# A decoder trunk in fp32: memory chunks in pairs per bank, a buffer for each square, and a first softmax of each pair left unscaled

## The chip, the cores and the metric

The kernel runs on one core of one Trainium2 chip. The metric is the time of one execution on the device in microseconds (us); the time of a kernel is the median of its runs. Beside these runs one execution was recorded by the hardware profiler, and all rows below come from it. Names: PE is the matrix engine (PEld its weight loads), DVE the vector engine, ACT the scalar engine, POOL the GpSimd engine, SP the engine that issues the loads of weights.

## The reference

Two layers on 512 tokens of width 1024. Each layer runs four sub-layers, and each of them is wrapped in two norms: x <- x + w * post_norm(f(pre_norm(x))).

```python
def rmsnorm(x, g):
    y = x32 * lax.rsqrt(jnp.mean(x32 * x32, axis=-1, keepdims=True) + RMS_EPS)
    return (y * g.astype(jnp.float32)).astype(x.dtype)

def diff_mixer(q, k, v, lam, subln, tab, lam_init):      # 4 heads, two softmaxes (e = 0, 1) each
    s = jnp.einsum('bthed,bshed->behts', qb, k) * scale + rel_bias(dist, tab)
    p = masked_softmax(s, dist >= 0)
    a = p[:, 0] - lam_full * p[:, 1]
    o = jnp.einsum('bhts,bshd->bthd', a, v)
    o = rmsnorm(o, subln) * (1.0 - lam_init)

def mem_xattn(h, m, wq, wkv, wo):                        # m: 256 memory tokens, 4 heads of 128
    q = (h @ wq).reshape(B, S, X_HEADS, X_DH)
    kv = (m @ wkv).reshape(B, m.shape[1], 2, X_HEADS, X_DH)
    ...

for i in range(DEPTH):
    x = x + 0.5 * rmsnorm(swiglu(rmsnorm(x, g_pre[0]), ...), g_post[0])
    x = x + rmsnorm(mixer(rmsnorm(x, g_pre[1]), ...), g_post[1])   # i = 0: sparse attentions; i = 1: latent + differential
    m = rmsnorm(mem, mem_norm[i])
    x = x + rmsnorm(mem_xattn(rmsnorm(x, g_pre[2]), m, ...), g_post[2])
    x = x + 0.5 * rmsnorm(swiglu(rmsnorm(x, g_pre[3]), ...), g_post[3])
```

## The kernel before, in words

Activations lie transposed in SBUF: 8 chunks of 128 features by 512 tokens. Every fp32 product is made of three matrix products of rounded parts: weights are split into `w_hi` and `w_lo`, activations into `h_hi` and `h_lo`, and `product` (lines 793 to 795) multiplies hi by hi, hi by lo and lo by hi. A weight tile of 128x1024 is a *unit*. It is loaded into one of 4 slots by SP, split by POOL (`w_hi` at line 642, then `w_lo` at line 644), and used by PE, which then counts `unit_done`. POOL splits unit u only after PE has finished unit u-4, the last user of the slot.

What PE makes of a unit is a *chunk* in one of 4 banks of PSUM. DVE or ACT copies it out and counts `chunk_out`, and PE waits for that before it writes the bank again.

A *seam* is the stretch between two sub-layers: the post norm of one, the sum into x, the pre norm of the next. The change touches the two **cross seams**, ahead of the two cross-attentions. There PE has two things to multiply. First come the 8 units of `xkv` (keys and values of the memory, 256 columns, 24 matmuls each), which `fill` in `out_projection` puts in three shares around the post norm's sums. Then come the 4 units of `xq` (queries, 512 columns, 8 tiles of three matmuls each). `pre_norm_by_halves` runs these in two halves: tiles 0 to 3 of all four units, then tiles 4 to 7. After the second half of the second unit PE sums the squares of x over the features (line 821), which waits for `pre_added`, and from these sums comes the scale of the queries.

Meanwhile DVE walks through the 8 chunks of x in `seam`: the sum into x (line 1767), the scaled next chunk (`scaled`, line 1760), the low part `h_lo` (line 1744), and a memory chunk out of its bank (`leave`, line 1839): one after each of chunks 0 to 2, all the rest after chunk 3. ACT makes `h_hi` (line 1339) and the square (line 1334) of every chunk in `pre_norm_parts`. The squares go to a ring of four buffers, so a square can wait for the add that frees its buffer. POOL adds the 7 squares to `sq_sum` (line 668, in `pre_norm`), but only after it has split the 4 units of `xq`, since `projection` has the splits first.

**Differential attention** (phase 2) takes 32 steps, two (e = 0 and 1) for each of 4 heads and 4 blocks of tokens. Per step PE makes the logits (line 1040), DVE adds the bias (line 1931), ACT takes exp and its row sum (line 1486). Three steps later DVE inverts the sum (`invert`, line 1941) and scales the probabilities (`scale`): for e = 0 line 1957; for e = 1 line 1949 puts lambda into the coefficient and line 1951 scales and adds the two. PE turns the result (line 1056, waiting for `scaled`) and multiplies it with the values (line 1073). Between these steps PE works off the remaining units of the odd projection (`OD_FILL`), which POOL splits.

## Time and profile before

| | before |
|---|---|
| median of 3 runs | 2281.11 us (2280.79 to 2283.26) |
| the profiled execution | 2285.34 us |
| its span, first to last instruction | 2283.3 us |
| PE busy | 2213.4 us (97%) |
| POOL busy | 1367.9 us (60%) |
| DVE busy | 1240.8 us (54%) |
| ACT busy | 544.7 us (24%) |
| mean granted clock of PE | 0.991 |

The profiled execution lies 4.2 us above the median of the runs, and 2.1 us above the highest of them; 2.0 us of it lie around the span. A row of a timeline gives the start of an instruction in us from the span's start, its duration, its shape, and in brackets how long its engine was idle before it and what ended that wait.

### The profile page before, as it was taken

The page shows a single profiled execution, that of the slowest core. Times are in us where ns is not written, and L with a number is a line of the kernel's source. Part 1 is how long each engine was busy: PE and PEld are TensorE (multiplying, and loading weights), DVE is VectorE, ACT ScalarE, POOL GpSimd, SP SyncE. Part 2 cuts the span into 40 slices and gives each one's busy share as a digit, 9 for nine tenths or more (in the row PEclk, how much of TensorE's full clock was granted, in tenths as well). Part 3 has the DMA queues.
Part 4 walks back from the last instruction along what each step waited for, and adds up shares of the span by engine and source line. Part 5 has one row for each costly group of instructions (what it writes and reads, how often), then busy time and mean ns, then how long its engine had stood idle before and what let it go on. Part 6 is the DMA issues. An engine that isn't in the chain of part 4 may idle for free.

```text
span 2283.3 us, 32890 instructions
## 1 busy us (share of the span) xinstructions
PE 2213.4 (97%) x11598; PEld 1869.2 (82%) x11598; DVE 1240.8 (54%) x2369; ACT 544.7 (24%) x1322; POOL 1367.9 (60%) x850
## 2 busy tenths in 40 slices
PE   8999999999999999999999999999999999999997
PEld 6888888778888888888898888888778888888886
DVE  6554215798976574552257444135577666654323
ACT  3111003228731531110030000013355145111000
POOL 6666665671448466666667666666432755766662
PEclk9999999999999999999999999999999999999998
DMA  6433332410123223333323333332221312333331
GB/s 238 151 92 100 93 93 74 135 47 20 55 85 102 65 84 92 101 90 94 102 66 110 101 92 94 95 97 89 70 70 45 113 56 65 101 99 94 94 95 52
DMA packets 62419, 206.14 MB, mean 90 GB/s; under 512 B 6832, under 2 KB 9264, under 8 KB 61925
## 3 DMA queue, kind: packets, MB, share of 16 engines
q1 hardware_dynamic: 55168, 187.79, 27.5%
q10 hardware_dynamic: 7140, 16.90, 2.2%
q8 instruction: 68, 1.11, 0.2%
q14 instruction: 43, 0.34, 0.0%
HBM read 201.98 MB, written 8.70 MB: 92 GB/s over the span
## 4 chain that ended last, share of the span: by engine, by line
PE 84%; DVE 11%; issue 2%; ACT 2%; DMA 1%; ACTq 0%; DVEq 0%; POOL 0%; POOLq 0%
PE bank L793 25%; PE bank L795 24%; PE bank L794 24%; PE bank L1073 3%; PE bank L1056 2%; DVE h_lo L1744 1%; PE bank L1040 1%; DVE top L2028 1%; DVE mem_sum L1911 1%; DVE ev_logit L1931 1%; DVE bank L1805 1%; PE bank L1037 1%; PE bank L821 1%; ACT h_hi L1339 1%; PE bank L845 1%
## 5 line engine op out<-in xcount | busy, mean ns | idle before, releaser
L644 POOL TENSOR_TENSOR w_lo<-w_raw,w_hi 128x1024 fp32r<-128x1024 f32 (+1 forms) x358 | 866.3, 2420 | 29.8
L793 PE MATMUL bank<-h_hi,w_hi 128*128 128x512 f32 (+1 forms) x2136 | 801.0, 375 | 12.2 <-DVE h_lo L1819 7.8
L794 PE MATMUL bank<-h_lo,w_hi 128*128 128x512 f32 (+1 forms) x2136 | 793.4, 371 | 0.0
L795 PE MATMUL bank<-h_hi,w_lo 128*128 128x512 f32 (+1 forms) x2136 | 793.4, 371 | 0.0
L642 POOL TENSOR_SCALAR w_hi<-w_raw 128x1024 fp32r<-128x1024 f32 (+1 forms) x358 | 380.0, 1061 | 688.2 <-PE bank L795 519.4
L793 PEld LDWEIGHTS bank<-h_hi,w_hi 128*128 128x128 f32 x2136 | 405.6, 190 | 87.6 <-issue 12.4
L795 PEld LDWEIGHTS bank<-h_hi,w_lo 128*128 128x128 f32 x2136 | 405.2, 190 | 69.4
L794 PEld LDWEIGHTS bank<-h_lo,w_hi 128*128 128x128 f32 x2136 | 405.6, 190 | 66.9
L793 PE MATMUL bank<-act_hi,w_hi 128*128 128x512 f32 (+1 forms) x792 | 290.1, 366 | 0.0
L794 PE MATMUL bank<-act_lo,w_hi 128*128 128x512 f32 (+1 forms) x792 | 289.4, 365 | 0.0
L795 PE MATMUL bank<-act_hi,w_lo 128*128 128x512 f32 (+1 forms) x792 | 289.4, 365 | 0.0
L1880 DVE TENSOR_TENSOR up<-bank,r_tok 128x512 f32<-128x512 f32 x88 | 60.6, 689 | 341.9 <-PE bank L795 341.9
L1441 ACT ACTIVATE gate<-gate 128x512 f32<-128x512 f32 x88 | 55.6, 632 | 755.5 <-DVE gate L1878 755.5
L1885 DVE TENSOR_SCALAR act_hi<-up 128x512 f32 (+1 forms) x88 | 191.6, 2177 | 11.8 <-DVE up L1883 11.2
L1856 DVE COPY y_ffn<-bank 128x512 f32<-128x512 f32 x28 | 19.4, 692 | 312.8 <-PE bank L795 312.8
L794 PEld LDWEIGHTS bank<-act_lo,w_hi 128*128 128x128 f32 x792 | 149.4, 189 | 24.3
L795 PEld LDWEIGHTS bank<-act_hi,w_lo 128*128 128x128 f32 x792 | 149.4, 189 | 24.0
L793 PEld LDWEIGHTS bank<-act_hi,w_hi 128*128 128x128 f32 x792 | 149.3, 189 | 24.0
L1847 DVE TENSOR_TENSOR sq_sum<-sq_sum,sq 128x512 f32<-128x512 f32 x42 | 96.9, 2307 | 28.0 <-ACT sq L1419 28.0
L1883 DVE TENSOR_TENSOR up<-gate,up 128x512 f32<-128x512 f32 x88 | 104.5, 1188 | 6.5 <-ACT gate L1441 1.3
L1419 ACT ACTIVATE sq<-y_ffn 128x512 f32<-128x512 f32 x24 | 15.2, 633 | 343.8 <-DVE y_ffn L1856 343.8
L1887 DVE TENSOR_TENSOR act_lo<-up,act_hi 128x512 f32 (+1 forms) x88 | 78.2, 889 | 9.4
(283 smaller groups left out, 2410.8 us busy)
## 6 DMA issues: line engine op xcount, KB each, us to landing
w_raw<-in_w_up SPq DMA_DIRECT2D x176, 512.0 KB, 3.6
w_raw<-in_w_down SPq DMA_DIRECT2D x64, 448.0 KB, 3.3
w_raw<-in_w_down SPq DMA_DIRECT2D x32, 512.0 KB, 3.5
w_raw<-in_w_ev_in SPq DMA_DIRECT2D x19, 512.0 KB, 3.6
w_raw<-in_w_xkv SPq DMA_DIRECT2D x16, 512.0 KB, 3.6
w_raw<-in_w_od_in SPq DMA_DIRECT2D x16, 512.0 KB, 3.6
bias_line_rows<-bias_lines ACTq DMA_DIRECT2D x1, 6400.0 KB
ev_strip<-bias_line_rows ACTq DMA_DIRECT2D x16, 256.0 KB, 2.9
```

Of the source, the lines that this page charges most:

```text
L642: pool.tensor_scalar(w_hi[j][:, 0:cols], raw[j][:, 0:cols], 1.0, 0.0, ALU.mult, ALU.add).then_inc(hi_split, 1)
L644: pool.tensor_tensor(w_lo[j][:, 0:cols], raw[j][:, 0:cols], w_hi[j][:, 0:cols].bitcast(F32), ALU.subtract).then_inc(split_done, 1)
L793: pe.matmul(out, w_hi[j][:, w], hi, start=first, stop=False)
L794: pe.matmul(out, w_hi[j][:, w], lo, start=False, stop=False)
L795: return pe.matmul(out, w_lo[j][:, w], hi, start=False, stop=last)
L1073: mm = pe.matmul(bank[B_O[chunk % 2]][features, tokens], v, probTs[t % N_PROBT][0:info["rows"], P * b:P * b + P], start=info["opens"] and ...
L1441: act.activation(gate[p][:], gate[p][:], ACT.Silu).then_inc(silu_done, 1)
L1847: dve.tensor_tensor(sq_sum[:], sq_sum[:], sq[c % 2][:], ALU.add).then_inc(sq_added, 1)
L1880: dve.tensor_tensor(up[p][:], bank[(c0 + k + 1) % R][:], r_sb[:], ALU.mult).then_inc(chunk_out, 1)
L1883: dve.tensor_tensor(up[p][:], gate[p][:], up[p][:], ALU.mult).then_inc(prod_done, 1)
L1885: dve.tensor_scalar(act_hi[:, 2 * i + n, :], up[p][:], 1.0, None, ALU.mult).then_inc(act_hi_done, 1)
L1887: dve.tensor_tensor(act_lo[:, 2 * i + n, :], up[p][:], act_hi[:, 2 * i + n, :].bitcast(F32), ALU.subtract).then_inc(act_done, 1)
```

## The change

**Memory chunks in pairs.** Two units of `xkv` now share a bank, side by side (256 + 256 columns). All 8 memory chunks thus fit into the 4 banks, and PE waits for no memory chunk to leave while it makes them. DVE takes a pair out with one instruction of 512 columns (`leave_pair`), after chunks 3, 4, 5 and 6 of x. The queries of unit k, which go to the bank of pair k, wait for that pair alone.

**A buffer for each square.** The 8 squares of a cross seam go to `sq_sum` and to 7 buffers of the cross-attention that are free at that time, so no square waits for an add. ACT also writes the high part a second time, into a bank of PSUM (`hi_whole`), and DVE takes `h_lo` from there. There is one such bank, so ACT's next copy waits for the last `h_lo`. PE waits for `hi_done` beside `lo_done`.

**First softmax of a pair unscaled.** For e = 0 DVE does nothing any more: exp puts the row sum into a table `diff_sum`. For e = 1 the coefficient is multiplied by that sum, so that the result is (sum of the first softmax) times what it was. The norm behind it takes the factor out again; its epsilon is multiplied by the square of the sum. The table has 16 columns, padded to 256 bytes, which holds those epsilons too.

```diff
+    diff_sum = keep.put("diff_sum", [P, 4, D_HEADS * NT], F32)
+    hi_whole = bank[B_STAT][:].bitcast(F32R)
-    def pre_ring(s):
-        return (sq[1], sq[0], step[0], step[1]) if s else (sq[1], sq[0])
-    def pre_square(s, c):
-        return sq_sum[:] if c == 0 else pre_ring(s)[(c - 1) % len(pre_ring(s))][:]
+    def pre_square(c):
+        return (sq_sum, *x_bufs[1], *x_bufs[2])[c][:]
...
                         if half == 0:
                             pe.wait_ge(split_done, u0 + k + 1)
-                            pe.wait_ge(chunk_out, c0 + k - R + 1)
+                            pe.wait_ge(chunk_out, c0 - 2 * X_HEADS + 2 * k + 2)
                         for c in range(4 * half, 4 * half + 4):
+                            pe.wait_ge(hi_done, SPLIT[f"pre{s}"] + c + 1)
                             pe.wait_ge(lo_done, SPLIT[f"pre{s}"] + c + 1)
...
                     for k in MEM_SHARES[share]:
-                        u, c = UNIT[f"xkv{mem}"] + k, CHUNK[f"xkv{mem}"] + k
-                        chunk_of_unit(u, c, u % R, c % R, mem_hi, mem_lo, MEM)
+                        u, c = UNIT[f"xkv{mem}"] + k, CHUNK[f"xkv{mem}"] + k // 2
+                        pe.wait_ge(split_done, u + 1)
+                        pe.wait_ge(chunk_out, c - R + 1)
+                        for t in range(KC):
+                            mm = product(c % R, u % R, t, mem_hi[:, t, :], mem_lo[:, t, :], t == 0, t == KC - 1,
+                                         MEM, MEM * (k % 2))
+                        mm.then_inc(unit_done, 1)
...
                 def square(c):
-                    ring = len(pre_ring(s))
-                    if c > ring:
-                        act.wait_ge(pre_added, PRE_ADD[s] + c - ring)
-                    act.activation(pre_square(s, c), x[:, c, :], ACT.Square).then_inc(sq_done, 1)
+                    act.activation(pre_square(c), x[:, c, :], ACT.Square).then_inc(sq_done, 1)
                 for c in range(KC):
                     act.wait_ge(x_done, X0[s] + c + 1)
+                    if c:
+                        act.wait_ge(lo_done, SPLIT[f"pre{s}"] + c)
                     g = G_PRE + KC * s + c
+                    act.activation(hi_whole, x[:, c, :], ACT.Copy, scale=gains[:, g:g + 1]).then_inc(hi_copied, 1)
                     act.activation(h_hi[:, c, :], x[:, c, :], ACT.Copy, scale=gains[:, g:g + 1]).then_inc(hi_done, 1)
...
+                        total = row_sum[:, j % 8, g:g + 1] if info["turns"] else info["sums"]
                         ins = act.activation(prob[:, at:at + w], logits[s % N_LOGIT][:, at:at + w], ACT.Exp, scale=-1.0,
-                                             bias=neg_max[:, j % 8, g:g + 1], accum_out=row_sum[:, j % 8, g:g + 1])
+                                             bias=neg_max[:, j % 8, g:g + 1], accum_out=total)
...
             def pre_norm(s, c):
-                dve.wait_ge(hi_done, SPLIT[f"pre{s}"] + c + 1)
-                dve.scalar_tensor_tensor(h_lo[:, c, :], x[:, c, :], gains[:, g:g + 1], h_hi[:, c, :].bitcast(F32),
+                dve.wait_ge(hi_copied, HI0[s] + c + 1)
+                dve.scalar_tensor_tensor(h_lo[:, c, :], x[:, c, :], gains[:, g:g + 1], hi_whole.bitcast(F32),
                                          ALU.mult, ALU.subtract).then_inc(lo_done, 1)
...
-                    if mem is not None and c < R:
-                        for k in range(c, c + 1) if c < R - 1 else range(c, 2 * X_HEADS):
-                            leave(f"xkv{mem}", k, k + 1, xkv[:, k, :], r_mem[:])
+                    if mem is not None and 3 <= c < 3 + X_HEADS:
+                        leave_pair(f"xkv{mem}", c - 3)
...
+            def leave_pair(name, p):
+                dve.wait_ge(unit_done, UNIT[name] + 2 * p + 2)
+                src = bank[(CHUNK[name] + p) % R][:].rearrange("p (k t) -> p k t", k=2)
+                dve.tensor_tensor(xkv[:, 2 * p:2 * p + 2, :], src, r_mem[:].unsqueeze(1).to_broadcast([P, 2, MEM]),
+                                  ALU.mult).then_inc(chunk_out, 2)
...
                 def scale(s):
+                    if not info["turns"]:
+                        return
                     dve.wait_ge(coef_done, j + 1)
-                    if phase == 2 and info["turns"]:
-                        w = info["w"]
-                        small(dve.tensor_tensor(coef[:, j % 8, 0:1], coef[:, j % 8, 0:1], lam[:, 0:1], ALU.mult))
-                        dve.wait_ge(scaled, j)
-                        dve.scalar_tensor_tensor(prob[:, 0:w], prob[:, 0:w], coef[:, j % 8, 0:1],
-                                                 probs_of(phase, s - 1)[:, 0:w], ALU.mult, ALU.add).then_inc(scaled, 1)
+                    if phase == 2:
+                        w, r = info["w"], coef[:, j % 8, 0:1]
+                        small(dve.scalar_tensor_tensor(r, r, lam[:, 0:1], info["sums"], ALU.mult, ALU.mult))
+                        dve.scalar_tensor_tensor(prob[:, 0:w], prob[:, 0:w], r,
+                                                 probs_of(phase, s - 1)[:, 0:w], ALU.mult, ALU.add).then_inc(scaled, 2)
                         return
...
-                rsqrt(("sub", 0), NT * D_HEADS, DV)
+                first, eps = diff_sum[:, 0, :], diff_sum[:, 1, :]
+                small(dve.scalar_tensor_tensor(eps, first, EPS, first, ALU.mult, ALU.mult))
+                rsqrt(("sub", 0), NT * D_HEADS, DV, eps)
```

Three places show what stands in the engines' order before and now. Names are those of the tiles (`bank` is PSUM); line numbers of the changed kernel are its own.

DVE in the first cross seam, before, from the sum into chunk 2 of x to that into chunk 4:

```order
L1767 TENSOR_TENSOR x_res<-x_res,bank 128x512
L1760 SCALAR_TENSOR_TENSOR bank<-ev_y,gains,bank 128x512
L1744 SCALAR_TENSOR_TENSOR h_lo<-x_res,gains,h_hi 128x512
L1839 TENSOR_TENSOR x_kv<-bank,r_mem 128x256
L1767 TENSOR_TENSOR x_res<-x_res,bank 128x512
L1760 SCALAR_TENSOR_TENSOR bank<-ev_y,gains,bank 128x512
L1744 SCALAR_TENSOR_TENSOR h_lo<-x_res,gains,h_hi 128x512
L1839 TENSOR_TENSOR x_kv<-bank,r_mem 128x256 x5
L1767 TENSOR_TENSOR x_res<-x_res,bank 128x512
```

DVE at the same place now, to the memory pair behind chunk 4:

```order
L1774 TENSOR_TENSOR x_res<-x_res,bank 128x512
L1767 SCALAR_TENSOR_TENSOR bank<-ev_y,gains,bank 128x512
L1751 SCALAR_TENSOR_TENSOR h_lo<-x_res,gains,bank 128x512
L1774 TENSOR_TENSOR x_res<-x_res,bank 128x512
L1767 SCALAR_TENSOR_TENSOR bank<-ev_y,gains,bank 128x512
L1751 SCALAR_TENSOR_TENSOR h_lo<-x_res,gains,bank 128x512
L1850 TENSOR_TENSOR x_kv<-bank,r_mem 128x512
L1774 TENSOR_TENSOR x_res<-x_res,bank 128x512
L1767 SCALAR_TENSOR_TENSOR bank<-ev_y,gains,bank 128x512
L1751 SCALAR_TENSOR_TENSOR h_lo<-x_res,gains,bank 128x512
L1850 TENSOR_TENSOR x_kv<-bank,r_mem 128x512
```

The memory chunks, five of which stood in one block after chunk 3, now leave by two at a time after chunks 3, 4, 5 and 6, and `h_lo` is made from `bank` where it was made from `h_hi`.

ACT in the first cross seam, chunks 0 to 2 of x, before:

```order
L1339 ACTIVATE h_hi_62<-x_res_49,gains_71 128x512
L1334 ACTIVATE sq_sum_68<-x_res_49 128x512
L1339 ACTIVATE h_hi_62<-x_res_49,gains_71 128x512
L1334 ACTIVATE sq1_67<-x_res_49 128x512
L1339 ACTIVATE h_hi_62<-x_res_49,gains_71 128x512
L1334 ACTIVATE sq0_66<-x_res_49 128x512
```

ACT at the same place now:

```order
L1342 ACTIVATE bank4<-x_res_49,gains_71 128x512
L1343 ACTIVATE h_hi_62<-x_res_49,gains_71 128x512
L1335 ACTIVATE sq_sum_68<-x_res_49 128x512
L1342 ACTIVATE bank4<-x_res_49,gains_71 128x512
L1343 ACTIVATE h_hi_62<-x_res_49,gains_71 128x512
L1335 ACTIVATE x_prob0_175<-x_res_49 128x512
L1342 ACTIVATE bank4<-x_res_49,gains_71 128x512
L1343 ACTIVATE h_hi_62<-x_res_49,gains_71 128x512
L1335 ACTIVATE x_prob1_176<-x_res_49 128x512
```

Each chunk has one more instruction, the copy to `bank4`, ahead of `h_hi`, and the squares go to `x_prob` in place of the ring.

DVE in differential attention, before, one pair of steps (384 is the block that comes in, 256 the one that is scaled; ISA is the bias and its row maximum):

```order
L1931 ISA od_logit1_136,neg_max_77<-bank2,od_strip0_150 128x384
L1931 ISA neg_max_77 128x1
L1839 TENSOR_TENSOR od_proj_133<-bank0,r_tok_65 128x512
L1941 RECIPROCAL coef_79<-row_sum_78 128x1
L1957 TENSOR_SCALAR od_prob2_140<-od_prob2_140,coef_79 128x256
L1931 ISA od_logit2_137,neg_max_77<-bank5,od_strip0_150 128x384
L1931 ISA neg_max_77 128x1
L1941 RECIPROCAL coef_79<-row_sum_78 128x1
L1949 TENSOR_TENSOR coef_79<-coef_79,lam_76 128x1
L1951 SCALAR_TENSOR_TENSOR od_prob3_141<-od_prob3_141,coef_79,od_prob2_140 128x256
```

DVE at the same place now:

```order
L1943 ISA od_logit1_137,neg_max_77<-bank2,od_strip0_151 128x384
L1943 ISA neg_max_77 128x1
L1844 TENSOR_TENSOR od_proj_134<-bank0,r_tok_65 128x512
L1943 ISA od_logit2_138,neg_max_77<-bank5,od_strip0_151 128x384
L1943 ISA neg_max_77 128x1
L1955 RECIPROCAL coef_79<-row_sum_78 128x1
L1966 SCALAR_TENSOR_TENSOR coef_79<-coef_79,lam_76,diff_sum_80 128x1
L1967 SCALAR_TENSOR_TENSOR od_prob3_142<-od_prob3_142,coef_79,od_prob2_141 128x256
```

Two instructions of the pair are gone, the reciprocal and the scaling of the first softmax.

## Rows read from the trace of the kernel before

**Rows 1.** What ended last, shares of the span by engine (page, part 4)
```profile
PE 84%; DVE 11%; issue 2%; ACT 2%; DMA 1%; ACTq 0%; DVEq 0%; POOL 0%; POOLq 0%
```

**Rows 2.** Waits of PE: engine, line, releaser: us in total, times, longest
```profile
PE bank L793 <- DVE x_kv L1839: 9.2, 8, 2.0
...
PE bank L1056 <- DVE od_prob L1951: 3.6, 4, 1.3
```

**Rows 3.** Timeline of PE, first cross seam: start us, us, instruction, [idle before <-releaser]
```profile
702.78 0.36 PE L793 MATMUL bank<-mem_hi,w_hi 128*128 128x256 f32 x1
...
707.93 0.36 PE L793 MATMUL bank<-mem_hi,w_hi 128*128 128x256 f32 x1 [2.05 <-DVE x_kv L1839]
...
719.79 0.36 PE L793 MATMUL bank<-mem_hi,w_hi 128*128 128x256 f32 x1 [0.85 <-DVE x_kv L1839]
...
722.72 0.40 PE L793 MATMUL bank<-h_hi,w_hi 128*128 128x512 f32 x1
...
734.99 0.39 PE L793 MATMUL bank<-h_hi,w_hi 128*128 128x512 f32 x1
...
736.65 0.50 PE L793 MATMUL bank<-h_hi,w_hi 128*128 128x512 f32 x1 [0.82 <-DVE h_lo L1744]
...
740.21 0.95 PE L821 MATMUL bank<-columns,sq_sum 128*128 128x1 f32 x8
```

**Rows 4.** Timeline of DVE, first cross seam
```profile
703.86 0.69 DVE L1767 TENSOR_TENSOR x_res<-x_res,bank 128x512 f32<-128x512 f32 x1
...
707.71 0.67 DVE L1767 TENSOR_TENSOR x_res<-x_res,bank 128x512 f32<-128x512 f32 x1
```

**Rows 5.** Timeline of POOL, first cross seam
```profile
703.40 1.05 POOL L642 TENSOR_SCALAR w_hi<-w_raw 128x1024 fp32r<-128x1024 f32 x1
...
706.88 1.49 POOL L642 TENSOR_SCALAR w_hi<-w_raw 128x1024 fp32r<-128x1024 f32 x1
...
724.22 2.40 POOL L644 TENSOR_TENSOR w_lo<-w_raw,w_hi 128x1024 fp32r<-128x1024 f32 x1
...
726.57 3.20 POOL L668 TENSOR_TENSOR sq_sum<-sq_sum,sq 128x512 f32<-128x512 f32 x2
...
737.80 1.05 POOL L642 TENSOR_SCALAR w_hi<-w_raw 128x1024 fp32r<-128x1024 f32 x1
```

**Rows 6.** Instructions that write h_lo: ns min/median/max, first and last start
```profile
L1744 DVE SCALAR_TENSOR_TENSOR h_lo<-x_res,gains,h_hi x16: 1743/2173/2432, 705.3 to 1834.7; 128x512 fp32r<-128x512 f32 x16
...
L2130 DVE SCALAR_TENSOR_TENSOR h_lo<-x_res,gains,bank x8: 742/746/749, 9.5 to 17.2; 128x512 fp32r<-128x512 f32 x8
```

**Rows 7.** Timeline of ACT, first cross seam
```profile
704.58 0.73 ACT L1339 ACTIVATE h_hi<-x_res,gains 128x512 fp32r<-128x512 f32 x1 [11.76 <-DVE x_res L1767]
...
705.21 0.61 ACT L1334 ACTIVATE sq_sum<-x_res 128x512 f32<-128x512 f32 x1
```

**Rows 8.** ACT's groups in the first 20 us: count | busy us, mean ns
```profile
L1350 ACT ACTIVATE bank<-x_res,gains 128x512 fp32r<-128x512 f32 x8 | 5.4, 674 | 3.4 <-DVE h_lo L2130 1.9 <-DMA x_res<-in_x 1.5
```

**Rows 9.** POOL's adds of line 668: ns min/median/max
```profile
L668 POOL TENSOR_TENSOR sq_sum<-sq_sum,sq x8: 1286/1429/1757, 726.6 to 1834.6; 128x512 f32<-128x512 f32 x8
```

**Rows 10.** Timeline of POOL, a seam in which DVE reads one SBUF operand
```profile
798.42 1.60 POOL L679 TENSOR_TENSOR sq_sum<-sq_sum,step 128x256 f32<-128x256 f32 x2
```

**Rows 11.** DVE's groups from 1586 to 1682 us: count | busy us, mean ns
```profile
L1957 DVE TENSOR_SCALAR od_prob<-od_prob,coef 128x512 f32<-128x512 f32 x4 | 5.9, 1468 | 0.1
...
L1941 DVE RECIPROCAL coef<-row_sum 128x1 f32<-128x1 f32 x32 | 5.0, 155 | 0.0
```

**Rows 12.** Timeline of DVE in differential attention
```profile
1629.08 2.83 DVE L1951 SCALAR_TENSOR_TENSOR od_prob<-od_prob,coef,od_prob 128x384 f32<-128x384 f32 x1
```

**Rows 13.** Timeline of POOL in differential attention
```profile
1629.13 2.38 POOL L644 TENSOR_TENSOR w_lo<-w_raw,w_hi 128x1024 fp32r<-128x1024 f32 x1
```

**Rows 14.** Timeline of PE in differential attention
```profile
1631.97 0.55 PE L1056 MATMUL bank<-ident,od_prob 128*128 128x128 f32 x3 [1.05 <-DVE od_prob L1951]
...
1670.28 1.12 PE L1056 MATMUL bank<-ident,od_prob 128*128 128x128 f32 x4 [1.25 <-DVE od_prob L1951]
```

More of the change, by code:

```diff
@@ L414, in build @@
     X0 = {s: sum((2 * KC if k in HALVED else KC) for k in range(1, s)) for s in range(9)}
-    HI0 = {s: sum(2 * KC for k in range(1, s) if k in HALVED) for s in range(9)}
+    HI0 = {s: sum((2 * KC if k in HALVED else KC) for k in range(1, s)) for s in range(9)}
     HALF0 = {s: sum((1 if len(HALVED[k]) == 1 else 6) for k in range(1, s) if k in HALVED) for s in range(9)}
@@ L472, in kind_of @@
                      v=[dv[:, h, j, :] for j in range(i + 1)], parts=[(0, w, od_strip[h % 3][:, off:off + w], None)],
-                     out=(h, slice(0, P), q), turns=e > 0)
+                     out=(h, slice(0, P), q), turns=e > 0, sums=diff_sum[:, 0, NT * h + i:NT * h + i + 1])
         elif kind == "mla":
@@ L1708, in rsqrt_op @@
                     dve.wait_ge(dve_done, rs_at[0])
-                if k == 0:
+                if k == 0 and eps is not None:
+                    ins = dve.scalar_tensor_tensor(value, stat, 1.0 / d, eps, ALU.mult, ALU.add)
+                elif k == 0:
                     ins = dve.tensor_scalar(value, stat, 1.0 / d, EPS, ALU.mult, ALU.add)
```

15 lines of the change are left out of this document (9 added, 6 removed).

## The prediction

> **What bounds the kernel now.** I read four views in this order. The chain of what ended last says that PE holds 84% of it and DVE 11% [rows 1]: the kernel ends when PE has done its matmuls, and an edit on DVE, ACT or POOL pays only where PE stands and waits for it. The waits of PE then say where. The largest that this change touches is for memory chunks that DVE has yet to take out of their banks: 9.2 us in 8 waits, four in each of the two cross seams. The next is for the second softmax of a pair: 3.6 us in 4 waits [rows 2].
>
> The timeline of PE in the first cross seam shows the four waits and a fifth [rows 3]. The reader is to see three things. Memory unit 3 starts at 702.78, and each of units 4 to 7 starts late, the first after 2.05 us, the last after 0.85 us. Queries start at 722.72. At 736.65 PE waits 0.82 us more for `h_lo` of chunk 7, and at 740.21 it sums the squares of x. I follow everything to that point, since the work of PE behind it is the same as before; the second seam, 1100 us later, repeats this one.
>
> The timeline of DVE shows why memory chunks leave late: one chunk of x takes it 707.71 - 703.86 = 3.85 us [rows 4], and 2.17 us of that is `h_lo` (median of 16) [rows 6]. It reads two operands from SBUF there. In the kernel's first norm, with POOL splitting as well, the same instruction takes 0.746 us with one operand in a bank [rows 6].
>
> The timeline of POOL shows what stands right behind. Splits of units follow one another by 706.88 - 703.40 = 3.48 us when POOL need not wait. The last split of `xq` starts its second part at 724.22, and only then come the 7 adds, from 726.57 to 737.80 [rows 5].
>
> **The change, part by part.**
>
> *Pairs per bank, on PE.* No memory unit waits any more. A unit lasts 722.72 - 719.79 = 2.93 us with its restart [rows 3]; without one I take 2.87. Units 3 to 7 then end at 702.78 + 5 x 2.87 = 717.1. The queries need 24 tiles to the sums; 18 of them took 734.99 - 722.72 = 12.27 us, 0.68 each, so 16.4 us. PE alone would be at its sums at 733.5, against 740.21: a gain of 6.7 us, the upper end. The added wait for `hi_done` stands on an instruction of each tile that waits for `lo_done` already, and ACT's `h_hi` (0.73 us) starts when its copy is done, as `h_lo` (0.75 us) does: I cost it at nothing.
>
> *Will DVE and ACT keep up?* Per chunk of x DVE now has: the sum 0.69, then it waits for ACT's copy to the bank, which I price as the copy to a bank in the first norm, 0.674 us [rows 8], while it makes the next scaled chunk; then `h_lo` at 0.75. That is about 2.2 us with the gaps, against 3.85. ACT's own work per chunk is 0.67 + 0.73 + 0.61 = 2.0 us [rows 7, 8], just under it, so the second high part hides behind DVE. A pair leaves with one instruction of the shape of the sum into x (one operand in a bank, 512 columns): 0.69 us after chunks 3 to 6. So pair 0 is out at 703.86 + 4 x 2.2 + 0.69 = 713.4 and pair 3 at about 722.0; `h_lo` of chunk 7 ends near 724. PE wants pair 0 at 717.1, pair 3 at 717.1 + 3 x 2.72 = 725.3, and chunk 7 at about 730. All of it is early, and `h_lo` may cost 0.8 us more per chunk before PE sees it.
>
> *Will POOL keep up?* What is late next is POOL. Its slot for `xq` unit 0 comes free when memory unit 4 is done, now 708.5, so six splits run without a wait from 703.40: 703.40 + 6 x 3.48 = 724.3. The fourth `xq` unit is wanted at 725.3, which just holds. Then the 7 adds. Before they took (737.80 - 726.57) / 7 = 1.60 us each, next to DVE's long `h_lo`. The shortest of them is 1.286 us [rows 9], and two adds of half that size with DVE on one SBUF operand take 1.60 us together [rows 10], so some 0.13 us lies between. DVE is done with the seam when they now begin, so I take 1.29 + 0.13 = 1.42 each: 724.3 + 9.9 = 734.2, and the sums on PE at 734.3. If the pace stays at 1.60 they end at 735.5. The squares are no bound any more: the eighth is done near 725. The gain per seam is 740.21 - 734.3 = 5.9 us, between 4.6 (slow adds) and 6.7 (PE alone). Two seams: **11.8 us**. POOL's next work, the splits of `xo`, starts 3.5 us sooner while PE is 5.9 sooner; they are wanted only after the cross-attention, so I count nothing there.
>
> *Differential attention.* Removed from DVE are 16 reciprocals of 0.155 us and 16 scalings, the widest of 1.47 us in the mean [rows 11]. PE's work is the same, and between the steps it has matmuls to fill with, so only its waits count. They sum to 3.6 us [rows 2], the upper end; the lower end is nothing. Two I can read. At 1629.08 the second softmax took 2.83 us [rows 12], because POOL's split started 0.05 us later and held it until its own end, 2.38 us on [rows 13]; PE lost 1.05 us [rows 14]. With a reciprocal and a scaling less in front, that instruction starts some 0.6 us sooner, ahead of the split: I count the 1.05. At the end of the phase PE waits 1.25 us at 1670.28 [rows 14] with nothing left to fill; there DVE's last pair gets shorter by a reciprocal and a scaling, but ACT's last exp holds it too: I count half, 0.6. Sum **1.65 us**. The two small instructions that are added at the norm of the heads cost DVE under 0.4 us (two reciprocals' worth), on a stretch in which PE has matmuls of the latent queries.
>
> A rule speaks against the 1.05. The Trainium skill, page "SBUF — State Buffer", section "Who interferes with whom", says that the pair of SBUF ports which the vector engine shares with GpSimd is locked for a whole instruction, and that the order of issue decides who waits. The trace agrees: 2.83 us against a split of 2.38 [rows 12, 13]. By that rule the time that the scalings lost to a split isn't saved but handed to the next instruction with two operands in SBUF, and the sum for this part would be 0.6 us in place of 1.65.
>
> *The sum.* 11.8 + 1.65 = 13.45 us. The profiled execution took 2285.34 us, so 2271.9 by this sum; it lies 4.2 us above the median of 2281.11, which gives **2267.6 us** for the median.
>
> **The rivals.**
>
> 1. *Collisions move to PE's path.* Of DVE's scalings in differential attention the widest average 1.47 us [rows 11], so several met a split, and PE did not notice. If three such meetings now fall on the second softmax and cost PE what the one at 1631.97 did, 1.05 each, against 0.6 won at the end, this part costs 2.5 us: 2281.1 - 11.8 + 2.5 = 2271.8. For it speaks the hold of a split in [rows 12, 13]; against it, that most of these steps leave PE a matmul or more of filling. The rule of the Trainium skill's page "SBUF — State Buffer" above describes this mechanism.
>
> 2. *The adds keep their pace.* If 1.60 us is POOL's own and not DVE's doing, the gain is 4.6 per seam: 2281.1 - 9.2 - 1.65 = 2270.3. For it: the mean of all seven in a row [rows 5]. Against it: the shortest, 1.286 [rows 9].
>
> 3. *PE alone.* If POOL's adds end by 733.5 and every wait for the second softmax goes [rows 2], 2281.1 - 13.4 - 3.6 = 2264.1.
>
> 4. *The change doesn't do what it says:* `h_lo` stays at 2.2 us in spite of the bank. A step without its leave is then 3.5 us, and pair 3 is out at 703.86 + 7 x 3.5 + 4 x 0.6 = 730.8. PE waits for it, and is at its sums at 730.8 + 3 x 2.72 = 739.0: a gain of 1.2 per seam, 2281.1 - 2.4 - 1.65 = 2277, no measurable change. Against it stand the 8 instructions of 0.746 us.
>
> 5. *Slower.* If `h_lo` waited out a whole split each time, 2.38 + 0.75 = 3.1 us, the late release of the pairs would be what PE waits for: 739.0 + 7 x 0.9 = 745.3, a loss of 5.1 per seam, 2281.1 + 10.2 - 1.65 = 2289.7. It ends over 0.2% slower from an `h_lo` of 2.8 us on (4.6 + 1.65 over two seams is 3.1 each; 739.0 + 7 x 0.62 = 740.2 + 3.1). The same 8 rows speak against it.
>
> **How the numbers follow.** Chances: forecast 0.55, rival 1 0.17, rival 2 0.12, rival 3 0.08, rival 4 0.06, rival 5 0.02. The likeliest gives 2267.6, with 2265.5 to 2270 as its own range. From rival 3 to rival 1 the range is 2264.1 to 2271.8; the median of three runs of before spans 2.5 us itself, so I set 2263.5 to 2273.5, which leaves out rivals 4 and 5 and some of the rest. About 0.2% (4.6 us) is what a measurement of this kernel can tell from no change. Faster by more: the first four cases, 0.92; within it: rival 4, 0.06; slower: rival 5, 0.02.
>
> **What would show it.** In the changed profile, no wait of PE for `x_kv`; `h_lo` of the cross seams near 0.75 us; memory units back to back, ending near 717; POOL's splits in one row to 724, its adds at 1.42 us after that; a wait of PE for POOL under 1 us before the sums, near 734; and the sums of the second seam some 13 us sooner than before. In differential attention fewer waits for the second softmax, above all none of 1 us. The forecast is wrong if `h_lo` from the bank is slow, if the queries wait for a pair or a split, or if the wait for the adds is over 2 us.

## The result, and the profile after

| | before | changed |
|---|---|---|
| median (7 runs each, side by side) | 2283.54 us | 2273.03 us (2271.34 to 2277.56) |
| ratio to before, 95% interval | | 0.9959 (0.9948 to 0.9971) |
| the profiled execution | 2285.34 us | 2271.58 us |
| DVE / ACT instructions | 2369 / 1322 | 2330 / 1338 |

The change is faster by 0.41%, some 9.4 us of 2283.5 (6.6 to 11.9 by the interval). (The two medians differ by 10.5 us, inside that interval.) The prediction had 13.45 us; the trace shows where the other 4 us are. (Its 2267.6 us stood on a median of 2281.11 from 3 runs of before, which is 2283.54 over 7.) The two profiled executions differ by 13.8 us, close to the forecast, but only by chance: 3.9 us of that lie in stretches that no edit touches, where the two executions differ in granted clock.

PE runs at a lower granted clock for some us at a time, at places that change from one execution to the next (from 505 to 515 us it was 0.55 before and 1.00 after, where the edits change nothing), and single executions of one kernel differ by several us. So I compare the traces stretch by stretch: both programs issue the same matmuls in the same order, and a stretch is the time from the start of one matmul to that of another in each trace. "Seam" runs from a matmul of the output projection (690.66 and 1780.33 in the trace before) to the sums of squares (740.21, 1840.07), "attention" from there to the first matmul of the projection behind it (768.33, 1868.16), and "differential" from the sums of squares of the token norm (1579.31) to the multiplication with the last values of the phase (1672.04).

| us | seam 1 | attention 1 | differential | seam 2 | attention 2 |
|---|---|---|---|---|---|
| before | 49.55 | 28.12 | 92.73 | 59.74 | 28.09 |
| changed | 43.74 | 29.59 | 91.09 | 53.92 | 29.58 |

The seams gave 5.81 and 5.82 us; the attentions behind them took back 1.47 and 1.49. The differential stretch can't be read so simply: before had PE at a granted clock of 0.66 from 1670 to 1675 us, where the changed kernel had 1.00 at the same place. Up to the matmul at 1670.28, at which that low clock begins, it takes 90.97 us before and 90.15 changed.

The waits of PE after [rows 2]:

```profile
PE bank L1055 <- DVE x_prob L1973: 4.3, 6, 1.6
...
PE bank L1055 <- DVE od_prob L1967: 3.3, 4, 1.4
...
PE bank L819 <- POOL sq_sum L666: 1.3, 2, 0.6
```

No wait for `x_kv` is left (9.2 us before). New is `x_prob` in the cross-attentions with 4.3 us; before it had 1.7 us, the longest 0.4. The waits for the second softmax fell by 0.3 us only, and still four of them.

The seam did what was forecast. `h_lo` from the bank and POOL's adds, ns min/median/max [rows 6, 9]:

```profile
L1751 DVE SCALAR_TENSOR_TENSOR h_lo<-x_res,gains,bank x16: 746/748/749, 702.3 to 1814.7; 128x512 fp32r<-128x512 f32 x16
...
L666 POOL TENSOR_TENSOR sq_sum<-sq_sum,x_prob x10: 1278/1289/1303, 721.5 to 1822.5; 128x512 f32<-128x512 f32 x10
```

The timeline of PE in the first seam and the head of the attention [rows 3]:

```profile
714.12 0.28 PE L793 MATMUL bank<-mem_hi,w_lo 128*128 128x256 f32 x1
714.24 0.40 PE L791 MATMUL bank<-h_hi,w_hi 128*128 128x512 f32 x1
...
731.39 1.05 PE L819 MATMUL bank<-columns,sq_sum 128*128 128x1 f32 x8 [0.64 <-POOL sq_sum L666]
...
742.99 0.44 PE L1055 MATMUL bank<-ident,x_prob 128*128 128x128 f32 x2 [0.17 <-DVE x_prob L1973]
...
745.42 0.44 PE L1055 MATMUL bank<-ident,x_prob 128*128 128x128 f32 x2 [1.56 <-DVE x_prob L1973]
```

Memory units run straight into the queries at 714.24, the sums wait 0.64 us for POOL, and then, 14 us on, stands a wait of 1.56 us that the kernel before doesn't have. What DVE and POOL did there, first in the changed kernel:

```profile
742.54 0.40 DVE L1973 TENSOR_SCALAR x_prob<-x_prob,coef 128x256 f32<-128x256 f32 x1
...
743.38 1.99 DVE L1973 TENSOR_SCALAR x_prob<-x_prob,coef 128x256 f32<-128x256 f32 x1
...
745.82 0.35 DVE L1973 TENSOR_SCALAR x_prob<-x_prob,coef 128x256 f32<-128x256 f32 x1
...
731.30 1.04 POOL L640 TENSOR_SCALAR w_hi<-w_raw 128x1024 fp32r<-128x1024 f32 x1
...
742.87 2.35 POOL L642 TENSOR_TENSOR w_lo<-w_raw,w_hi 128x1024 fp32r<-128x1024 f32 x1
```

and at the same place in the kernel before:

```profile
751.25 0.66 DVE L1957 TENSOR_SCALAR x_prob<-x_prob,coef 128x256 f32<-128x256 f32 x1
...
752.37 0.35 DVE L1957 TENSOR_SCALAR x_prob<-x_prob,coef 128x256 f32<-128x256 f32 x1
...
749.41 2.35 POOL L644 TENSOR_TENSOR w_lo<-w_raw,w_hi 128x1024 fp32r<-128x1024 f32 x1
```

The last split of `xo`, the output weights of the cross-attention, ended 11.55 us behind the sums before (751.76 against 740.21) and ends 13.83 us behind them now (745.22 against 731.39), because PE gained 5.8 us and POOL 3.5. Before, it caught the first block's scaling, and cost it 0.3 us. Now it starts 0.51 us ahead of the second block's and holds it until 745.22; PE waits for that block with nothing else to do.

In the differential attention the wait that I meant to remove is there again, at the same matmul, 6.5 us earlier in the trace. DVE, POOL and PE [rows 12 to 14]:

```profile
1621.45 1.10 DVE L1966 SCALAR_TENSOR_TENSOR coef<-coef,lam,diff_sum 128x1 f32<-128x1 f32 x1
1622.65 2.77 DVE L1967 SCALAR_TENSOR_TENSOR od_prob<-od_prob,coef,od_prob 128x384 f32<-128x384 f32 x1
...
1621.48 1.06 POOL L640 TENSOR_SCALAR w_hi<-w_raw 128x1024 fp32r<-128x1024 f32 x1 [5.63 <-PE bank L793]
1622.63 2.37 POOL L642 TENSOR_TENSOR w_lo<-w_raw,w_hi 128x1024 fp32r<-128x1024 f32 x1
...
1625.47 0.55 PE L1055 MATMUL bank<-ident,od_prob 128*128 128x128 f32 x3 [1.04 <-DVE od_prob L1967]
```

The coefficient (a single column, 0.22 us where no split is near) takes 1.10 us beside the split's first part, and the second softmax then starts 0.02 us behind its second part and waits that out too.

### The profile page after: what moved, and what is told of

Its sections match the earlier page's. It is cut to its first block, busy times and chain, and to the rows that moved or that the text cites. A ratio compares the mean times of both kernels' runs of the same rounds, so it can differ in the third digit from the quotient of the medians.

```text
span 2269.6 us, 32970 instructions
## 1 busy us (share of the span) xinstructions
PE 2206.7 (97%) x11598; PEld 1863.7 (82%) x11598; DVE 1215.8 (54%) x2330; ACT 553.9 (24%) x1338; POOL 1363.1 (60%) x850
## 4 chain that ended last, share of the span: by engine, by line
PE 84%; DVE 9%; issue 2%; POOL 2%; ACT 1%; DMA 1%; ACTq 0%; DVEq 0%; POOLq 0%
PE bank L791 25%; PE bank L793 25%; PE bank L792 25%; PE bank L1072 3%; PE bank L1055 2%; PE bank L1039 2%; POOL w_lo L642 1%; POOL sq_sum L666 1%; DVE top L2044 1%; DVE mem_sum L1923 1%; DVE ev_logit L1943 1%; DVE bank L1810 1%; PE bank L819 1%; DVE x_res L1818 1%; PE bank L1036 1%
```

## Experiments

**Theory A:** the seams gave 11.6 us, the last split of `xo` took back 3.0 us in the attentions, and the differential attention gave a few tenths. The rivals stand in the expectations. Stretches of all kernels are in a table behind the runs.

**The last split later, alone.**

```diff
-                units(UNIT[f"xo{n}"], KC // 2)
+                for k in range(KC // 2 - 1):
+                    straight(UNIT[f"xo{n}"] + k)
+                pool.wait_ge(scaled, JOB0[1 if n == 0 else 4] + 16)
+                straight(UNIT[f"xo{n}"] + KC // 2 - 1)
```

> The changed kernel, but POOL starts the last of the four splits of xo only when the cross-attention has scaled all its 16 blocks. Nothing else moves. Theory A (the last split meets the scaling): the scaling takes 0.35 us again, PE's wait of 1.56 us goes in both cross-attentions, about 3.0 us faster than the changed kernel, ratio to the kernel before about 0.9946. Theory B (the wait comes from the start of the attention, not from POOL): the wait stays and the ratio is the changed kernel's 0.9959, or worse if the unit now comes too late for the output projection.

The second block's scaling and PE's use of the first two blocks in its timeline, then PE's waits for `x_prob`:

```profile
744.43 0.35 DVE L1976 TENSOR_SCALAR x_prob<-x_prob,coef 128x256 f32<-128x256 f32 x1
...
744.03 0.44 PE L1058 MATMUL bank<-ident,x_prob 128*128 128x128 f32 x2
...
744.84 0.44 PE L1058 MATMUL bank<-ident,x_prob 128*128 128x128 f32 x2
```

```profile
PE bank L1058 <- DVE x_prob L1976: 0.8, 2, 0.4
```

The second scaling takes 0.35 us, PE doesn't wait, and the attentions take 27.91 and 27.90 us in place of 29.59 and 29.58: 3.36 us in all, as theory A has it; B falls. The ratio, 0.9951 (0.9938 to 0.9965), agrees with both, being too wide for 3 us; the stretches decide.

**The adds on DVE.** POOL's `pre_norm` goes, and behind its seam loop DVE does:

```diff
+                acc = bank[B_STEP[0]][:]
+                for c in range(1, KC):
...
+                    dve.tensor_tensor(sq_sum[:] if c == KC - 1 else acc, sq_sum[:] if c == 1 else acc, pre_square(c),
+                                      ALU.add).then_inc(pre_added, 1)
```

> The changed kernel, but in the two cross seams DVE adds the seven squares in a bank of PSUM when its seam is done (it idles 12.31 us there), and POOL goes from the splits of xq straight to those of xo. Theory A (the change gave 11.6 us in the seams, and 3 us were given back because POOL's last split of xo now meets DVE's scaling of the first probabilities, 1.99 us in place of 0.35): the splits of xo are then paced by PE freeing their slots, from 728 to 742 us in place of 731.3 to 745.2, so the scaling is short again; PE's waits of 0.64 us ahead of the sums and 1.56 us in the attention go, in both seams: about 4.2 us faster than the changed kernel, ratio to the kernel before about 0.994. Theory B (the 1.56 us come from the start of the attention itself, whatever POOL does): only the 0.64 us go, 1.3 us in all, ratio 0.9953, and the wait of about 1.5 us stays.

The timeline of DVE (its adds, the first scaling) and of POOL (the last split of `xq`, the first and the last of `xo`):

```profile
724.19 1.97 DVE L1755 TENSOR_TENSOR bank<-sq_sum,x_prob 128x512 f32<-128x512 f32 x1
726.26 3.11 DVE L1755 TENSOR_TENSOR bank<-bank,x_prob 128x512 f32<-128x512 f32 x4
...
745.74 0.63 DVE L1975 TENSOR_SCALAR x_prob<-x_prob,coef 128x256 f32<-128x256 f32 x1
...
723.20 2.40 POOL L642 TENSOR_TENSOR w_lo<-w_raw,w_hi 128x1024 fp32r<-128x1024 f32 x1
732.31 1.05 POOL L640 TENSOR_SCALAR w_hi<-w_raw 128x1024 fp32r<-128x1024 f32 x1 [6.71 <-PE bank L783]
...
743.87 2.35 POOL L642 TENSOR_TENSOR w_lo<-w_raw,w_hi 128x1024 fp32r<-128x1024 f32 x1
```

POOL now waits 6.71 us for a slot before its first `xo` split, so PE sets its pace. The last split ends 11.54 us behind the sums, as in the kernel before (11.55), and meets the first scaling again (0.63 us). Seams 42.94 and 53.14, attentions 28.10 and 28.11: 4.5 us together, against 4.2 by theory A. The ratio is 0.9944 (0.9930 to 0.9957).

**Shorter holds.** `w_lo` of `xo` and of the odd projection in two instructions of 512 columns:

```diff
+                for k in range(pieces):
+                    at = slice(cols // pieces * k, cols // pieces * (k + 1))
+                    ins = pool.tensor_tensor(w_lo[j][:, at], raw[j][:, at], w_hi[j][:, at].bitcast(F32), ALU.subtract)
+                    ins.then_inc(split_done if k == pieces - 1 else lo_piece, 1)
```

> The changed kernel, but POOL makes w_lo of the xo units and of the units of the odd projection behind the first four in two instructions of 512 columns in place of one of 1024, so that each holds for about 1.2 us and not 2.4. Theory A (an instruction of DVE with its operands in SBUF waits out the POOL instruction that it meets): the scaling at the start of the cross-attention takes at most 1.5 us, PE's wait there falls from 1.56 to under 1 us, and in the differential attention the second softmax takes at most 1.7 us where it took 2.77, and PE's wait of 1.04 us goes; 2 to 4 us faster than the changed kernel. Theory B (the durations are DVE's own or come from the sum of POOL's traffic): 1.99 and 2.77 us stay, and the time is that of the changed kernel, or longer by the added POOL instructions, about 0.1 us each.

The timeline of DVE, POOL and PE where the changed kernel has its wait of 1.04 us:

```profile
1623.80 1.08 DVE L1974 SCALAR_TENSOR_TENSOR coef<-coef,lam,diff_sum 128x1 f32<-128x1 f32 x1
1624.98 1.69 DVE L1975 SCALAR_TENSOR_TENSOR od_prob<-od_prob,coef,od_prob 128x384 f32<-128x384 f32 x1
...
1623.82 1.05 POOL L641 TENSOR_SCALAR w_hi<-w_raw 128x1024 fp32r<-128x1024 f32 x1 [5.49 <-issue]
1624.95 2.84 POOL L645 TENSOR_TENSOR w_lo<-w_raw,w_hi 128x512 fp32r<-128x512 f32 x2
...
1626.72 0.55 PE L1063 MATMUL bank<-ident,od_prob 128*128 128x128 f32 x3
```

In the differential attention the second softmax now waits out half a `w_lo`: 1.69 us for 2.77, and PE's wait of 1.04 us is gone (the differential stretch falls from 91.09 to 90.29). So its length is POOL's doing, and B falls. In the attentions the single long collision became three short ones (scalings of 0.84, 0.91 and 0.83 us, waits of 0.61, 0.48 and 0.41), and the stretch won 0.18 us: shorter holds meet more instructions. Theory A's 2 to 4 us come out as 1.2 in the stretches, and in time nothing shows, 0.9958 (0.9944 to 0.9971).

**Both of the last two.**

> The two edits together: DVE adds the squares of the cross seams, and w_lo of the xo units and of the odd projection is made in two instructions each. Theory A: 4.2 us from the first and 1 to 2 us from the differential attention, 5 to 6 us faster than the changed kernel, ratio to the kernel before about 0.9935. Theory B: 1.3 us faster than the changed kernel, ratio 0.9953.

Measured 0.9945 (0.9932 to 0.9959). Its seams are those of the adds on DVE and its differential stretch that of the short holds (90.26); the attentions, 28.29 and 28.71, are worse than with the adds alone. Theory A's 5 to 6 us come out as 4.6 in the stretches.

**Only the seams.** The changed kernel with the old differential attention:

> The changed kernel with the differential attention as it was before: only the two cross seams are changed. Theory A (the seams gave 11.6 us and lost 3 in the attentions behind them, the differential attention gave 0.4): PE's waits for x_prob total 4.3 us as in the changed kernel, and the time is the changed kernel's within 0.5 us, ratio to the kernel before 0.996. Theory C (the differential attention gave its 1.65 us, and the shortfall lies in the seams): 1.7 us slower than the changed kernel, ratio 0.9966, with waits for the second softmax of 3.6 us.

Ratio 0.9960 (0.9945 to 0.9975), `x_prob` 4.3 us, as A says. But waits for the second softmax are 2.5 us in 3, fewer than the changed kernel's 3.3: neither theory had that. The wait of 1.05 us that the kernel before has at 1631.97 isn't there, although the code of this phase is the same. Before, the second softmax began 0.05 us ahead of POOL's `w_lo` (1629.08 against 1629.13) and was held. Here it began 0.04 us ahead (1620.64 against 1620.68), took 0.62 us, and the split took 2.80 us in place of 2.38. Up to the matmul of 1670.28 the phase takes 90.17 us, as in the changed kernel (90.15).

**Only the differential attention.**

> The kernel before with the new differential attention alone. Theory A (a split of POOL that held a scaling of the first softmax now holds the coefficient or the second softmax, so the waits move but do not go): PE's waits for the second softmax total about 3.3 us against 3.6, one of them still about 1 us, ratio to the kernel before 0.9998. Theory C (the prediction): that wait goes, 1.65 us faster, ratio 0.9993, waits of PE there under 2 us.

Ratio 1.0003 (0.9994 to 1.0012), waits 3.3 us in 4, the longest 1.4. The waits say A; C's 0.9993 lies just below the interval. The profiled execution can't be set against that of before as a whole, because the first seam, though its code is that of before, ran otherwise in this execution. Its timeline of DVE:

```profile
706.00 2.20 DVE L1748 SCALAR_TENSOR_TENSOR h_lo<-x_res,gains,h_hi 128x512 fp32r<-128x512 f32 x1
...
709.92 1.19 DVE L1748 SCALAR_TENSOR_TENSOR h_lo<-x_res,gains,h_hi 128x512 fp32r<-128x512 f32 x1
...
712.83 1.10 DVE L1748 SCALAR_TENSOR_TENSOR h_lo<-x_res,gains,h_hi 128x512 fp32r<-128x512 f32 x1
```

Two of the `h_lo` met POOL's splits for a shorter time (POOL had just waited 1.86 us for a slot, behind 5 us of PE at a granted clock of 0.66), and seam 1 took 48.25 us, 1.3 less than before. The last split of `xo` ended 13.82 us behind the sums, as in the changed kernel (13.83), and the same wait of 1.56 us for `x_prob` is there, though neither the seam nor the attention was edited. The attention took 31.08 us, 3.0 more than before: behind that wait the granted clock was 0.66 from 750 to 755 us.

**Single memory chunks.** All of the change but the pairs: `chunk_of_unit` and `leave` as before.

> The changed kernel, but each memory chunk has a bank of its own as before, and leaves as before: one after each of chunks 0 to 2 of x, five after chunk 3. The fast h_lo, the squares' buffers and the differential attention stay. Theory D (the pairs are what removes PE's waits): the four waits for x_kv come back in each seam with some 4 us, 8 us slower than the changed kernel, ratio 0.9994. Theory E (a step of DVE of 2.1 us in place of 3.85 frees the banks in time by itself; only the block of five leaves still holds DVE up to the end of unit 7): one wait of about 1 us or less per seam, at most 2 us slower than the changed kernel, ratio 0.996 to 0.997.

The one wait in the timeline of PE's memory units, first seam, and the sum of such waits:

```profile
706.90 0.36 PE L791 MATMUL bank<-mem_hi,w_hi 128*128 128x256 f32 x1 [0.64 <-DVE x_kv L1841]
```

```profile
PE bank L791 <- DVE x_kv L1841: 1.3, 2, 0.6
```

One wait of 0.64 us per seam, and POOL's wait ahead of the sums swallows it: seams 43.80 and 54.01, within 0.1 us of the changed kernel's, ratio 0.9959 (0.9944 to 0.9972). Theory E holds. What removes the waits for `x_kv` here is the fast `h_lo`; beside it the pairs add nothing that can be measured.

**`h_lo` from SBUF.** Pairs and buffers stay, the second high part goes.

> The changed kernel, but DVE makes h_lo of the cross seams from h_hi in SBUF as before, and ACT writes no second high part. Pairs, buffers of the squares and the differential attention stay. Theory A: h_lo takes 2.2 us next to POOL's splits, a step of DVE 3.5 us, the last pair leaves about 8 us later and PE's queries wait for it: the gain falls by some 4.6 us per seam, 9 us slower than the changed kernel, ratio 0.9998 (rival 4 of the prediction). Theory F (with pairs and buffers PE has slack enough): h_lo is slow but PE waits for less than 2 us per seam, ratio 0.997.

`h_lo` (ns min/median/max), PE's first query, and windows of 5 us around it (us, then busy us of PE, PEld, DVE, ACT and POOL, the granted clock, DMA share, GB/s):

```profile
L1748 DVE SCALAR_TENSOR_TENSOR h_lo<-x_res,gains,h_hi x16: 1150/2050/2579, 702.2 to 1827.1; 128x512 fp32r<-128x512 f32 x16
```

```profile
716.87 0.77 PE L791 MATMUL bank<-h_hi,w_hi 128*128 128x512 f32 x1 [2.61 <-issue]
```

```profile
710.00:715.00 5.00, 4.26 (x36) 4.06 (x34) 4.88 (x4) 1.41 (x3) 4.92 (x3) 1.00 0.49 153
715.00:720.00 5.00, 3.13 (x8) 2.51 (x9) 4.88 (x5) 1.24 (x2) 4.92 (x4) 0.61 0.37 107
720.00:725.00 5.00, 5.00 (x17) 4.00 (x16) 4.88 (x7) 1.24 (x2) 4.92 (x3) 0.70 0.49 122
```

Ratio 0.9996 (0.9987 to 1.0006): without the bank almost nothing is left, as A and rival 4 have it. The way is not theirs. It is the first query that waits, for pair 0, which leaves from 716.10 on; PE stands 2.61 us. Then the clock column (third from the end) drops to 0.61, towards the lower of the two levels, 1.2 GHz, and the next five tiles take 6.35 us in place of 3.4. So seam 1 loses 2.6 by the wait and 3.0 by the clock, less the 0.64 that it no longer waits for POOL: 4.95. The attention wins 1.0 back. The memory units themselves wait for no chunk in this run, so the pairs do remove those waits even with a slow `h_lo`; the wait has only moved to the first query.

**The ring of four.** `pre_ring` as before, with ACT's wait for the adds.

> The changed kernel, but the squares of the cross seams go to the ring of buffers as before (two in the first seam, four in the second), so ACT waits for POOL's adds, which begin only when POOL has split xq. Pairs, the second high part and the differential attention stay. Theory A (a buffer for each square is needed for the fast seam): square 3 of the first seam waits for the first add, near 722.9 us, the later chunks of x follow the adds at 1.4 us each, the last pair leaves DVE some 5 us after PE wants its bank; in the second seam the ring holds up chunk 6 alone, some 3 us: 6 to 8 us slower than the changed kernel, ratio 0.9985 to 0.9995. Theory G (PE does not notice, since it waits for the adds in any case): within 1 us of the changed kernel, ratio 0.996.

The timeline of ACT, first seam:

```profile
713.89 0.71 ACT L1350 ACTIVATE h_hi<-x_res,gains 128x512 fp32r<-128x512 f32 x1
722.74 0.63 ACT L1342 ACTIVATE sq<-x_res 128x512 f32<-128x512 f32 x1 [8.14 <-POOL sq_sum L670]
```

I had misread the ring: it has four buffers in both seams, not two in the first. ACT stands 8.1 us in each until POOL's first add frees one, and the seams take 47.72 and 57.92 us, 4.0 more each, part of it at a low clock. The attentions are back at 28.11, so 5.0 us remain; ratio 0.9973 (0.9961 to 0.9984). The buffers are needed (G falls), and less is lost than I had put.

**Three edits together:** adds on DVE, the last split late, short holds in the odd projection.

> The changed kernel with three edits: DVE adds the squares of the cross seams, the last split of xo comes when the cross-attention has scaled its 16 blocks, and w_lo of the odd projection (behind its first four units) is made in two instructions of 512 columns. Theory A from the stretches of the single edits: 0.8 us per seam and 1.7 per attention from the first two (5.0 in all), 0.8 in the differential attention: 5.8 us faster than the changed kernel, ratio to the kernel before 0.9934. Theory H (the edits compete: with POOL 10 us earlier at xo its three first splits meet the head of the attention instead): 3 us faster at most, ratio 0.9946.

2269.34 us, 0.9935 (0.9922 to 0.9949). That is theory A's ratio, though H's 0.9946 lies in the interval too. In the stretches above the three edits win 5.9 us, so H falls; both attentions take 27.81 us, less than in any kernel above.

**The three edits with the old differential attention, and the changed kernel beside it.**

> The kernel with the three edits, but with the differential attention as it was before: the first softmax of each pair is inverted and scaled by DVE. Theory A (what the differential attention gains is set by how long a split of POOL holds DVE, not by the 32 instructions removed): the stretch of PE from the end of the token norm to the last values of the differential attention is within 0.5 us of the 90.28 us that the three edits have, the ratio to the kernel before 0.9935. Theory C (the removed instructions are worth their 1.65 us once the splits are short): the stretch is 91.9 us, the ratio 0.9942.

> The changed kernel once more, beside the kernel of the other run on the same chip: ratio to the kernel before 0.9959 as at first, some 5 us slower than the three edits. Theory H (the three edits gained from the chip they ran on): no more than 2 us between them.

The old differential attention with the three edits: 2267.19 us, 0.9924 (0.9911 to 0.9938). The changed kernel again: 2273.98 us, 0.9952 (0.9939 to 0.9966). The differential stretch is 91.07 us against 90.28 with the new one, but the stretch of 33 us behind it is shorter by as much (31.06 against 31.90), at full clock in both: 122.13 us together against 122.18. Neither A nor C: the new form wins 0.8 us and loses it at once at the head of the latent attention, where PE waits 0.73 us for `mla_k` and with the old form doesn't. With the old differential attention the three edits are 6.8 us ahead of the changed kernel on one chip, so the lead isn't the chip's. In the two profiled executions 2.2 us of it lie in the stretch behind the differential attention, where the changed kernel had a mean granted clock of 0.90 and this one 1.00; whether the edits do that or chance, no run shows.

| us | seam 1 | attention 1 | differential | seam 2 | attention 2 |
|---|---|---|---|---|---|
| last split late | 43.74 | 27.91 | 91.06 | 53.94 | 27.90 |
| adds on DVE | 42.94 | 28.10 | 91.08 | 53.14 | 28.11 |
| short holds | 43.76 | 29.41 | 90.29 | 53.96 | 29.41 |
| both of these two | 42.94 | 28.29 | 90.26 | 53.14 | 28.71 |
| only the seams | 43.76 | 29.59 | 91.93 | 53.96 | 29.59 |
| only differential | 48.25 | 31.08 | 91.47 | 59.73 | 28.11 |
| single chunks | 43.80 | 29.55 | 91.06 | 54.01 | 29.57 |
| `h_lo` from SBUF | 48.69 | 28.57 | 91.89 | 58.84 | 28.62 |
| ring of four | 47.72 | 28.11 | 91.40 | 57.92 | 28.11 |
| three edits | 42.94 | 27.81 | 90.28 | 53.14 | 27.81 |
| three edits, old differential | 42.94 | 27.82 | 91.07 | 53.14 | 27.82 |
| changed kernel again | 43.74 | 29.58 | 91.07 | 53.97 | 31.08 |

(The differential column holds a stretch of low clock in before, only the seams, only differential, `h_lo` from SBUF and, at its very end, the ring. So do both seams of `h_lo` from SBUF and of the ring, seam 1 and attention 1 of only differential, and attention 2 of the changed kernel again.)

## Why the prediction was wrong

**The seams: right in sum.** 5.9 us each was forecast, 5.8 came. The memory units ended at 714.24, which is 717.3 in before's time (717.1 forecast; PE ran 3.0 us ahead there from earlier clock differences). A step of DVE took 2.11 us and 2.70 with a pair, the copy to the bank 0.692, POOL's adds 1.29 each at a pitch of 1.41 (1.42 forecast), and the wait for them 0.64 (under 1). One heading was wrong: I put the vanished waits under the pairs, and the run with single chunks shows that the fast `h_lo` and the buffers do it without them.

**The step that failed** is the last sentence of the part on POOL: the splits of `xo` start "3.5 us sooner while PE is 5.9 sooner; they are wanted only after the cross-attention, so I count nothing there". When the splits are wanted was the wrong question. What counts is what DVE does while they run, and the 2.3 us by which they moved against PE put the last one on the second block's scaling. Cost: 1.47 and 1.49 us, taken away again by delaying that one split. At a low clock it can be double: the second attention of the repeated changed kernel took 31.08 us, 3.0 more than before. My list of what would make the forecast wrong doesn't have it.

**Differential attention: missed, by less.** I counted 1.05 us for the wait at 1631.97, "ahead of the split". DVE did come sooner, but not past the split: the coefficient began 0.03 us ahead of its first part and was held, and the wait is 1.04 us. The trace of before already had the rows that speak against the step. The sum took only the second part of the split into account; its first part began 1.15 us sooner and held the coefficient:

```profile
1628.47 0.57 DVE L1949 TENSOR_TENSOR coef<-coef,lam 128x1 f32<-128x1 f32 x1
...
1627.98 1.06 POOL L642 TENSOR_SCALAR w_hi<-w_raw 128x1024 fp32r<-128x1024 f32 x1 [5.63 <-PE bank L795]
```

An instruction that starts 0.6 us sooner than 1629.08 falls into that first part, not ahead of the split. The time that the scalings had lost went to the next instruction, as the groups of DVE show (count | busy us, mean ns), before and then after:

```profile
L1949 DVE TENSOR_TENSOR coef<-coef,lam 128x1 f32<-128x1 f32 x16 | 3.0, 185 | 0.6
```

```profile
L1966 DVE SCALAR_TENSOR_TENSOR coef<-coef,lam,diff_sum 128x1 f32<-128x1 f32 x16 | 8.6, 535 | 0.6
```

The 16 coefficients went from 3.0 to 8.6 us in sum. This is the rule weighed in the prediction (the Trainium skill, "SBUF — State Buffer", section "Who interferes with whom": the shared pair is locked for a whole instruction); the trace agrees, with 1.10 us for a single column beside a split of 1.06. Who waits can't be told from starts this close: DVE began 0.05 and 0.03 us ahead of a split's part and was held, and 0.04 us ahead in the run of the seams alone and wasn't. The 0.6 at the end of the phase didn't come either: the last wait is 1.36 us where it was 1.25.

What the phase did win, 0.82 us up to the matmul of 1670.28, is at a place that the forecast doesn't name. Before, a scaling of the first softmax took 2.44 us at 1654.23, beside a split. DVE adds the bias behind it, and PE's four logits, one of which waits for that, took 1.48 us; now they take 0.70. The hold itself went on to the coefficient (1.95 us at 1647.98 in the changed kernel), which those logits don't wait for. The timeline of PE, before and then after:

```profile
1656.15 1.48 PE L1040 MATMUL bank<-od_proj 64*128 64x256 f32 x4
```

```profile
1649.69 0.70 PE L1039 MATMUL bank<-od_proj 64*128 64x256 f32 x4
```

What this part is worth stays open between nothing (90.15 against 90.17 in the run of the seams alone, which lacks the wait of 1.05 us; 122.13 against 122.18 with the three edits) and some 0.8 us (90.15 against 90.97 in before's execution).

**The sum as measured:** 11.6 - 3.0 + (0 to 0.8) = 8.6 to 9.4 us, against 9.4 by the ratio. By that ratio the forecast's median of before becomes 2271.8 us, inside the wide range, outside the likeliest one (2265.5 to 2270), and just what rival 1 gives. That agreement is chance. Rival 1 named the mechanism, a collision that moves onto PE's path, but put it in the differential attention; it struck behind the seams, and its 2.5 us are other terms than the 3.0 lost here. Rivals 2 to 5 fell: adds at 1.29, PE waiting for POOL, `h_lo` at 0.748.

## What to carry to other kernels

When an edit brings the bounding engine forward by more than a helper, look at everything that the helper still has to do behind that place, and lay its long instructions against what runs at the new offset (5.8 against 3.5 us here), even if their result is wanted much later. An instruction that is removed because it waited for a lock leaves that wait to the next one that needs the lock, unless the lock is free by then; price it by what waits behind that next one. And where several edits are made at once, run them apart: here one (the bank for `h_lo`, with the buffers that it needs) is enough for all that the seams gave. A wait that hangs on hundredths of a microsecond, seen in one execution, is not a sum to win.

## What the runs showed of the hardware

A pause of PE can cost more than its length. In the ring's first seam PE stood 2.88 us before 725.43, and the 5 us from 725 had a granted clock of 0.66; the 2.61 us in the run with `h_lo` from SBUF were followed by 0.61. It need not: the wait of 1.56 us for `x_prob` stands nine times in the traces of the changed kernel and its variants here, and the clock stayed at 1.00 behind seven of them. Behind the other two it fell, in the run of the differential attention alone (0.66 from 750 to 755 us) and in the second attention of the repeated changed kernel (0.66 from 1843 to 1848), and each time the attention took 1.5 us more.

The 2.2 us of `h_lo` from SBUF are not its own but a step shared with POOL's splits: the same code ran at 1.10 and 1.19 us in one execution and at 2.23 at the same place in another. With one operand in a bank it took 746 to 749 ns in all 16, beside the same splits. The first add on DVE, the only one of its seven with both operands in SBUF, took 1.97 us and ended 0.56 us behind the split beside it; the next ones, 0.78 us with one operand in a bank, ran while POOL stood still and show nothing of this. The Trainium skill, "SBUF — State Buffer", section "Who interferes with whom", has this condition (two inputs in SBUF against a reading GpSimd); the trace agrees with the numbers of `h_lo`. It isn't the only case in these traces: the scaling of `x_prob`, with one wide operand in SBUF, was held as well (1.99 us for 0.35).
